# Two more weight slabs as seven-product pairs, scatter units between the halves of the last product, and uneven parts of the final store

**Profiler page.** The page is one execution under the profiler, slowest core; times in us unless marked ns, Lnnn a source line. Parts: engine busy times, 40 slices in busy tenths (PEclk is TensorE's granted clock), DMA queues, the critical chain, the costliest instruction groups (busy, mean ns, idle before and its releaser), DMA issues.

```text
span 1899.0 us, 22343 instructions
## 1 busy us (share of the span) xinstructions
PE 1777.8 (94%) x9262; PEld 1053.6 (55%) x9262; DVE 651.9 (34%) x1328; ACT 376.9 (20%) x853; POOL 330.0 (17%) x193
## 2 busy tenths in 40 slices
PE   6999999999999988788799999999999998888887
PEld 3595567999634333233266755689995343333323
DVE  2853354565411211111158433435643111121103
ACT  3223334101301010010132242340112110101002
POOL 2520006953100000000035100276610000000000
PEclk9999999999999999999999999999999999999999
DMA  9525152425999999999992244214378999999996
GB/s 386 202 92 223 66 221 80 178 89 211 363 419 427 428 427 428 428 428 428 405 392 100 89 183 177 100 45 177 134 293 342 428 428 428 427 428 426 428 429 269
DMA packets 55717, 553.19 MB, mean 291 GB/s; under 512 B 6080, under 2 KB 10560, under 8 KB 13632
## 3 DMA queue, kind: packets, MB, share of 16 engines
q1 hardware_dynamic: 51840, 549.13, 70.0%
q10 hardware_dynamic: 3776, 2.62, 0.4%
HBM read 547.54 MB, written 4.19 MB: 291 GB/s over the span
## 4 chain that ended last, share of the span: by engine, by line
PE 67%; DMA 30%; DVE 2%; issue 1%; SPq 0%; ACT 0%; DVEq 0%
PE psum L1403 17%; PE psum L1644 14%; DMA ring<-in_w_up 9%; DMA dense<-in_w_down 8%; PE psum L1152 8%; DMA ring<-in_w_gate 8%; PE psum L1154 7%; DMA dense<-in_w_gate 4%; PE psum L1161 4%; PE psum L471 2%; PE psum L1322 2%; PE psum L1111 2%; PE psum L1242 1%; PE psum L1606 1%; PE psum L1498 1%; DMA ring<-in_w_in 1%
## 5 line engine op out<-in xcount | busy, mean ns | idle before, releaser
L1644 PE MATMUL psum<-ring,dense 128*64 128x512 f32 x992 | 223.5, 595 | 34.0 <-DMA ring<-in_w_gate 19.0
L1644 PE MATMUL psum<-dense 128*64 128x512 f32 x704 | 159.2, 596 | 22.6 <-DMA dense<-in_w_gate 16.8
L1644 PEld LDWEIGHTS psum<-ring,dense 128*64 128x64 f32 x992 | 71.0, 137 | 177.3 <-issue 144.5
L1152 PE MATMUL psum<-hT,ring 128*128 128x384 f32 x464 | 153.4, 488 | 0.0
L2513 DVE TENSOR_TENSOR state<-state,psum 128x512 f32<-128x512 f32 x32 | 22.0, 689 | 369.7 <-PE psum L1644 331.7
L888 POOL TENSOR_TENSOR tmp<-square 128x384 f32<-128x384 f32 x5 | 5.0, 997 | 817.8 <-ACT square L1780 817.8
L1154 PE MATMUL psum<-ring,hT 128*128 128x512 f32 x288 | 126.5, 594 | 0.0
L1152 PEld LDWEIGHTS psum<-hT,ring 128*128 128x128 f32 x464 | 87.5, 190 | 60.8 <-issue 1.4
L1644 PEld LDWEIGHTS psum<-dense 128*64 128x64 f32 x704 | 50.5, 137 | 125.6 <-issue 92.2
L2088 ACT ACTIVATE kcT<-psum 32x512 f32<-32x512 f32 x60 | 35.2, 587 | 421.0 <-PE psum L1644 420.6
L2550 DVE COPY decays<-psum 16x512 f32<-16x512 f32 x60 | 41.3, 689 | 218.1 <-PE psum L1644 217.7
(11 more groups left out here) (329 smaller groups left out, 2725.1 us busy)
## 6 DMA issues: line engine op xcount, KB each, us to landing
ring<-in_w_in SPq DMA_DIRECT2D x60, 1024.0 KB, 10.4
dense<-in_w_gate SPq DMA_DIRECT2D x30, 2048.0 KB, 36.8
ring<-in_w_up SPq DMA_DIRECT2D x30, 2048.0 KB, 37.4
ring<-in_w_gate SPq DMA_DIRECT2D x30, 2048.0 KB, 36.4
wide<-in_w_up SPq DMA_DIRECT2D x22, 2048.0 KB, 37.9
dense<-in_w_down SPq DMA_DIRECT2D x20, 2048.0 KB, 40.3
ring<-in_w_mod SPq DMA_DIRECT2D x38, 1024.0 KB, 8.6
ring<-in_w_down SPq DMA_DIRECT2D x18, 2048.0 KB, 39.3
```

The lines of the kernel that those rows point to most:

```text
L1152: last = M.matmul(psum[:, bank, 0:T], ring[:, n % RING, k, cols], hT[:, k, :], start=k == 0, stop=k == KD - 1)
L1644: last = M.matmul(psum[HALF * half:HALF * (half + 1), bank, :], lhsT(k), SPARE_BLOCKS[2 * kk + half] if spare else w[:, kk, half * SLAB:(h ...
```

**Starting point.**

| | before |
|---|---|
| median of 3 runs | 1902.43 us (1901.15 to 1903.16) |
| the profiled execution | 1900.78 us |
| its span in the profile | 1899.0 us |
| mean granted TensorE clock | 0.999 |
| PE busy | 1777.8 us (94%) |
| DVE, ACT, POOL busy | 651.9, 376.9, 330.0 us |
| DMA moved | 553.19 MB, 291 GB/s over the span |

**Task.**

```python
for l in range(DEPTH):                       # DEPTH = 2, for the prompt and for the sample
    h = rmsnorm(x, norm_mix[l]) * (1 + m[1]) + m[0]          # m: modulation, a product with w_mod
    aq, ak, av, bq, bk, bv, cq, ck, cv, cg, gates = split(h @ w_in[l])   # ck times 64 ** -0.5
    aq, ak = rope(aq), rope(ak)                              # the sample's tokens only
    a_o = diff_output(diff_attention(aq, ak + cache, av + cache, lam), diff_norm[l])
    b_o = softmax or neighbourhood attention(bq, bk, bv, cache, na_rpb[l])
    c_o = retention_output(bidirectional_retention(cq, ck, cv, ...), cg, ret_norm[l])
    x = x + m[2] * (sum of sigmoid(gates) * branch products) @ w_out[l]
    h = rmsnorm(x, norm_ffn[l]) * (1 + m[4]) + m[3]
    x = x + m[5] * expert_choice_ffn(h, 16 experts)          # gate, up and down products of 1024 x 1024
y = rmsnorm(x)
```

**Patch.** The pair form is used for slabs 1 (ak) and 6 (cq, ck) as well, so a layer has eight pairs in place of four. The two pairs of slab 1 run ahead of the attention, after groups 0 to 3 and 8, and their sums are made by VectorE between its rotations; the weight slab orders change with it. GpSimd adds the neighbourhood window in four parts per bias, one bias earlier and one later. ck's scale becomes a step of its own on ScalarE. Attention a is filled with six pairs, attention b with what is left, some groups split over two steps. In the experts' end, two of the last quad's eight scatter units run between the halves of the last product's second part, and the final store is cut 1, 2, 2 and 3 chunks in place of 2, 2, 2, 2.

```diff
+Y_PARTS = [slice(0, 1), slice(1, 3), slice(3, 5), slice(5, KD)]
+SCATTERED_BETWEEN = 2
-FIRST_PAIRED, LAST_PAIRED = 3, 4
-Z_PAIRS = [(slab, p) for slab in (FIRST_PAIRED, LAST_PAIRED) for p in range(2)]
+PAIRED = {1: 12, 3: 4, 4: 16, 6: 20}
+Z_PAIRS = [(slab, p) for slab in PAIRED for p in range(2)]
+PAIRS_AHEAD = 2
...
-        ROTATED = [AQ + c for c in range(4)] + [AK + c for c in range(4)]
+        ROTATED = [AQ + c for c in range(4)] + [AK + c for c in (0, 2, 1, 3)]
...
+            banks = S + TR[1:] if i < PAIRS_AHEAD else Z_PAIR_BANKS
+            a, b, c = [banks[(i + n) % 3] for n in range(3)]
...
-        Z_FIRST = 11
+        Z_AHEAD = [0, 1, 2, 3, 8, 9, 10]
-        MODS_IN_A = 3
+        MODS_IN_A = 2
...
-            return [[("pair", l, i), ("half", l, i)][h:h + 1] for i in range(len(Z_PAIRS)) for h in range(2)] + [[("z", l, 19 + t)] for t in range(3)] + [
-                [("mod", l, m[0]), ("mod", l, m[1])], [("modT", l, m[0]), ("mod", l, m[2])], [("modT", l, m[1]), ("modT", l, m[2])]]
+            steps = [[("pair", l, i), ("half", l, i)][h:h + 1] for i in range(PAIRS_AHEAD, len(Z_PAIRS)) for h in range(2)]
+            return steps + [[("mod", l, m[0]), ("mod", l, m[1])], [("modT", l, m[0]), ("modT", l, m[1]), ("z", l, 19)]]
...
-            steps = [[("norm", l, t), ("z", l, 22 + t)] for t in range(4)] + [[("z", l, 26)], [("z", l, 27)]]
-            steps += [[("z", l, 28), ("mod", l, m[3]), ("mod", l, m[4])], [("z", l, 29)], [("z", l, 30)], [("modT", l, m[3]), ("mod", l, m[5])],
-                      [("z", l, 31)], [("z", l, 32)]]
+            steps = [[("norm", l, 0), ("z", l, 20)], [("norm", l, 1), ("z", l, 21)], [("norm", l, 2), ("z", l, 26)], [("norm", l, 3), ("begun", l, 27)],
+                     [("rest", l, 27), ("mod", l, m[2])], [("modT", l, m[2]), ("begun", l, 28)], [("rest", l, 28), ("mod", l, m[3])],
+                     [("modT", l, m[3]), ("z", l, 29)], [("mod", l, m[4]), ("begun", l, 30)], [("rest", l, 30), ("modT", l, m[4]), ("mod", l, m[5])],
+                     [("modT", l, m[5]), ("z", l, 31)]]
...
-        SLABS = [FIRST_SLABS[l] + [("w_in", j) for j in range(1, 6)] + [("mod", j) for j in DENSE_MODS[l][0:MODS_IN_A]]
+        SLABS = [FIRST_SLABS[l] + [("w_in", j) for j in (2, 1, 3, 4, 6)] + [("mod", j) for j in DENSE_MODS[l][0:MODS_IN_A]]
...
GpSimd:
+                    def add_window(b):
+                        for part in range(4):
+                            rows = bias[b].rearrange("p h (r c) -> p (h r) c", c=GRID_W)[:, 8 * part:8 * (part + 1)]
+                            G.tensor_tensor(rows, rows, c_("window").unsqueeze(1).to_broadcast([P, 8, GRID_W]), ALU.add).then_inc(bias_ready, 1)
                     z_pair_weight_sums(0)
                     z_pair_weight_sums(1)
                     pool.wait_ge(const_in_sb, 32 + 16 * layer)
+                    pool.wait_ge(bias_in, at(bias_in, 32))
+                    add_window(0)
...
-                    for b in bias:
-                        rows = b.rearrange("p h (r c) -> p (h r) c", c=GRID_W)
-                        G.tensor_tensor(rows, rows, c_("window").unsqueeze(1).to_broadcast([P, 32, GRID_W]), ALU.add).then_inc(bias_ready, 1)
                     z_pair_weight_sums(2)
                     z_pair_weight_sums(3)
+                    add_window(1)
+                    for i in range(4, len(Z_PAIRS) - 1):
+                        z_pair_weight_sums(i)
+                    pool.wait_ge(bias_ready, at(bias_ready, 8))
+                    pool.wait_ge(chunk_ready, at(chunk_ready, 1))
+                    pool.wait_ge(lam_sum, at(lam_sum, 1))
+                    z_pair_weight_sums(len(Z_PAIRS) - 1)
...
TensorE:
-                    for g in range(Z_FIRST):
+                    for g in Z_AHEAD[0:5]:
+                        z_group(layer, g)
+                    for i in range(PAIRS_AHEAD):
+                        z_pair(layer, i)
+                        z_half(layer, i)
+                    for g in Z_AHEAD[5:]:
                         z_group(layer, g)
...
                             for k in range(KD):
+                                if k == KD // 2 and part:
+                                    scatter(QUADS - 1, range(SCATTERED_BETWEEN))
                                 if k == KD // 2:
                                     pe.wait_ge(last_rest[part], at(last_rest[part], 16))
...
                     last_down_product()
-                    scatter(QUADS - 1)
+                    scatter(QUADS - 1, range(SCATTERED_BETWEEN, KD))
...
ScalarE:
+                        if t in (5, 6):
+                            sc.wait_ge(z_pair_summed, at(z_pair_summed, 4 * len(Z_PAIRS)))
+                            A_.activation(zT[:, CK + t - 5, :], zT[:, CK + t - 5, :], ACT.Copy, scale=SCALE).then_inc(ck_scaled, 1)
...
VectorE:
-                    for c in range(8):
+                    def rotate(c):
...
+                    for c in range(4):
+                        rotate(c)
+                    for i in range(PAIRS_AHEAD):
+                        z_begin_sums(i)
+                        z_end_sums(i)
+                        dve.wait_ge(z_pair_summed, at(z_pair_summed, 4 * i + 4))
+                        rotate(4 + 2 * i)
+                        rotate(5 + 2 * i)
                     for n in range(UNITS):
                         row_max(n)
                         normalise(n)
-                        if n < 2 * len(Z_PAIRS):
-                            (z_begin_sums, z_end_sums)[n % 2](n // 2)
+                        (z_begin_sums, z_end_sums)[n % 2](PAIRS_AHEAD + n // 2)
...
-                    residual(QUADS - 1)
+                        residual(QUADS - 1, (range(SCATTERED_BETWEEN), range(SCATTERED_BETWEEN, KD))[part])
```

More of the change, by code:

```diff
@@ L262, in build @@
         Z_TOKEN_SUMS = [in_chunks(Z_TOKENS[:, n * 768:(n + 1) * 768], 4) for n in range(4)]
-        Z_WEIGHT_SUMS = [[in_chunks(dense[:, c * T + n * SLAB:c * T + (n + 1) * SLAB], 4) for n in range(3)] for c in (CG, CQ)]
+        Z_SUM_PLACES = [dense[:, c * T:c * T + 3 * SLAB] for c in (CG, CQ)] + [const[:, CONST_HEAD:CONST_HEAD + 3 * SLAB]]
+        Z_WEIGHT_SUMS = [[in_chunks(Z_SUM_PLACES[2 if i + 1 == len(Z_PAIRS) else i % 2][:, n * SLAB:(n + 1) * SLAB], 4) for n in range(3)]
+                         for i in range(len(Z_PAIRS))]
         z_first = square_mem[:, 0:TOKENS]
@@ L526, in build @@
         CHAIN_FILL = [chain_fill(l) for l in range(DEPTH)]
-        FILL = [x for l in range(DEPTH) for x in START_FILL[l] + [("z", l, g) for g in range(Z_FIRST)]
-                + [y for step in A_FILL[l] + B_FILL[l] for y in step if y[0] not in ("pair", "half")] + CHAIN_FILL[l]]
+        FILL = [x for l in range(DEPTH) for x in START_FILL[l] + [("z", l, g) for g in Z_AHEAD]
+                + [("z",) + y[1:] if y[0] == "rest" else y for step in A_FILL[l] + B_FILL[l] for y in step if y[0] not in ("pair", "half", "begun")] + CHAIN_FILL[l]]
         def f_of(kind, l, i):
@@ L870, in _ @@
                             load_expert(i)
-                for n in range(KD // 2):
+                for n, chunks in enumerate(Y_PARTS):
                     sp.wait_ge(y_ready, n + 1)
-                    sp.dma_start(y_out[:, 2 * n:2 * n + 2, :], hT[:, 2 * n:2 * n + 2, :]).then_inc(stored, 16)
-                sp.wait_ge(stored, 32 * DEPTH + 8 * KD)
+                    sp.dma_start(y_out[:, chunks, :], hT[:, chunks, :]).then_inc(stored, 16)
+                sp.wait_ge(stored, 32 * DEPTH + 16 * len(Y_PARTS))
                 sp.wait_ge(v_stored, 32 * DEPTH)
@@ L1133, in z_first_half, with z_begun, z_rest, z_group @@
                                      start=k == 0, stop=False)
-                    def z_group(l, g):
+                    def z_begun(l, g):
+                        z_group(l, g, range(KD // 2))
+                    def z_rest(l, g):
+                        z_group(l, g, range(KD // 2, KD))
+                    def z_group(l, g, chunks=range(KD)):
                         slab, j, kind = Z_GROUPS[g]
@@ L1140, in z_group @@
                             first_half_here(n)
-                        if g == 19:
-                            pe.wait_ge(z_pair_summed, at(z_pair_summed, 4 * len(Z_PAIRS)))
                         bank = bank_free(f)
                         cols = slice(j * P, (j + 1) * P)
-                        begun = g < BEGUN[l]
-                        for k in range(KD // 2 if begun else 0, KD):
+                        if g < BEGUN[l]:
+                            chunks = range(KD // 2, KD)
+                        for k in chunks:
                             if j == 0 and k == KD // 2:
@@ L1166, in z_weights @@
                         slab, p = Z_PAIRS[i]
-                        return [[z_weight_quarter(layer, slab, p, kh, nh) for nh in range(2)] for kh in range(2)], Z_WEIGHT_SUMS[p]
+                        return [[z_weight_quarter(layer, slab, p, kh, nh) for nh in range(2)] for kh in range(2)], Z_WEIGHT_SUMS[i]
```

(39 more changed lines are left out.)

40 lines of the change are left out of this document (22 added, 18 removed).

**Forecast.** It took TensorE, without a gap in the projection stage, as the bound, except where VectorE's rotations hold up the first scores: +0.5 us from both slabs, 0.6 us per layer and 0 to 0.4 us saved, 1901 us, range 1892 to 1908 us.

**After the run.** New time over old: 1.0083, so slower.

| | before | after |
|---|---|---|
| median | 1901.79 us (1900.39 to 1903.16) | 1917.55 us (1916.54 to 1918.99) |
| the profiled execution, its span | 1900.78, 1899.0 us | 1916.54, 1914.6 us |
| mean granted TensorE clock | 0.999 | 0.993 |
| PE, DVE, POOL busy | 1777.8, 651.9, 330.0 us | 1779.3, 689.6, 374.5 us |

The change makes the kernel slower: ratio 1.0083, 95% interval 1.0066 to 1.0101, about 15.8 us. The forecast was 1901 us in a range of 1892 to 1908 us.

The account below looks back on a forecast made before the run.

Parts of the forecast that it names:

- TensorE's work falls by 1 us per pair: Projection stage: a pair of ordinary groups costs 10.3 us on TensorE, in the seven-product form 9.3 us.
- The retention's slab saves its 2 us per layer: Projection stage: the retention slab's pairs save 2 us per layer, which should reach the end as TensorE has no gap.
- Scores 4.5 us later in layer 0: Ahead of layer 0's first scores: VectorE's added sums and GpSimd's moved weight sums delay them by 4.5 us.
- the row at 92.72 us: Layer 0's first scores: the next chain piece starts at 92.72 us, after VectorE ends the last rotated chunk at 92.1 us.
- At the same place in layer 1: Layer 1's first scores: no later than before, since GpSimd starts far sooner there.
- My strongest rival: Ahead of both layers' scores: VectorE and GpSimd delay each other, scores 8 us late each, 1913 us; no chance of its own.
- The sum: Whole kernel: keys' slab +4.5 us once, retention's slab -2 us per layer, scatter units and final store; about -1 us.
- The end: Experts' end: scatter units save some 0.6 us per layer, the final store 0 to 0.4 us; 1.2 to 1.6 us together.
- The scatter units: Last product: two units of 0.65 us fill its 0.51 us wait for its second half, saving some 0.6 us per layer.
- The uneven final store: End of the kernel: the final store gives 0 to 0.4 us.

**Why the prediction was wrong.**

The change makes two more weight slabs per layer in the seven-product form, moves two scatter units into the last product, and cuts the final store unevenly. I forecast 1901 us (about -1 us); it took 1917.55 against 1901.79 us.

**Main cause.** Two losses, each removed by itself. The first and larger: the keys' pairs (slab 1 in the seven-product form) stand ahead of the first attention scores, where VectorE's rotations share the time with GpSimd. They bring 4.1 us of sums to VectorE and 12 us of work to GpSimd in each layer, and VectorE's operations on SBUF go three times slower while GpSimd runs (5.33 us against 1.76 us for four products). With the keys' slab made by ordinary groups again the kernel took 1903.97 us, 13.6 us less. With most of GpSimd's sums and window add there cut to a few columns, and everything else as changed, it took 1898.36 us, and VectorE's 65 instructions in each layer's stretch fell from 52 and 55 us to 26 us. The eight rotations of a layer were as slow before the change: 43 us, and 44 and 43 us now, where eight of them at 2.6 us, the time of one without GpSimd beside it, make 21 us. But VectorE had 3.0 and 8.2 us of idle time among them then, and ended the last one 0.1 us ahead of the scores. The added sums, and the small operations that now run beside GpSimd (4.6 and 8.7 us, where they took 1.8 us), used up more than that. How much of the loss VectorE's added sums alone would make, without GpSimd's added work, no run shows. The second: in layer 0 the first gate slab's ring buffer was now that of slab 8, whose last group came at the very end of the fillers, so its load was issued at 279.09 us, when TensorE had 3.6 us of work left; it stood idle for 3.9 us. With that group made sooner the kernel took 1911.46 us, 6.1 us less. With both taken away it took 1897.44 us; the two add up, and what is left is a gain of 4.3 us.

**TensorE's work falls by 1 us per pair: right.** A pair takes 9.1 us in the chain against 10.3 us for two groups. From the first whole z group to the first scores, the kernel with the keys by groups takes 2.4 us longer in each layer than the one with GpSimd's work cut, and TensorE is busy all through both.

**"The retention's slab saves its 2 us per layer": the work is saved, the time is not.** The reason given was that TensorE has no gap. In the kernel with both losses removed TensorE works 2.2 and 2.1 us less between the first scores and the first gate group, but the stretch takes 185.0 and 182.3 us in place of 184.9 and 182.6: TensorE's idle time there grew from 0.3 us to 2.6 and 2.1 us. In the changed kernel layer 1's stretch is 0.8 us shorter. The 4.3 us that this kernel gains lie elsewhere: in its profiled execution 1.4 us ahead of the first scores, where half of the window add has moved out, and 2.2 us behind the first gate groups, of which the scatter units' new place is worth 0.8 us, less 0.9 us of a longer start. Where the rest comes from stays open.

**Scores 4.5 us later in layer 0: right in size, partly in mechanism.** The stretch from the first whole z group to the scores grew by 5.2 us. The mechanism named was 4 us of sums on VectorE and two more of GpSimd's weight sums beside its rotations. The sums are there (4.1 us). GpSimd's work in its new place cost 1.0 us on the rotations and 2.8 us on the small operations, which the forecast left out, and 2.9 us of it all went into VectorE's idle time. That the last rotation holds up the scores in the kernel before is right; they begin at 92.23 us, 0.1 us behind its end (the row at 92.72 us that the forecast named is the work behind them).

**"At the same place in layer 1": this step failed.** The forecast had layer 1's scores no later than before, as GpSimd would start far sooner there; they came 5.6 us later. GpSimd did start 12 us sooner against the z groups (its first weight sums 11 us behind the first whole group, not 23), but no sooner than in layer 0 (8 us behind), and this only put it beside the first rotations and the small operations: five of these, on one to eight columns, took 6.2 us, which had taken 1.1 us. The sums of pair 0 then stood behind the fourth rotation, and TensorE waited 6.7 us for them. With these sums ahead of that rotation, and GpSimd's work untouched, the stretch fell from 63.2 to 57.7 us, the length that it had before the change. My strongest rival ("late in both layers", 1913 us) came nearest, with 8 us per layer where 5.2 and 5.6 us were measured; I gave it too little weight because I took an earlier start for a harmless one.

**The first gate slab: a term that was missing.** The sum had none for the slab order, though the change rewrites it; it cost 6.1 us. Layer 0 has seven modulation slabs in its fillers; with two in place of three in the first lot, three in place of two come between slab 8 and the first gate slab, and in a ring of four that ties the gate slab to slab 8. This could be read off the diff. Layer 1 has six, and there was no wait there.

**The clock: not thought of.** Behind each wait TensorE works at the lower of its two levels for a while: eight products of a pair took 2.93 us in place of 1.46 us behind a wait of 4.6 us, and the gate group 8.24 us in place of 5.33 us. The windows view of the changed kernel around the second wait (after the stretch its length, busy time and count of PE, PEld, DVE, ACT and POOL, then the granted clock, the DMA share and GB/s):

```profile
1004.00:1012.00 8.00, 8.00 (x51) 8.00 (x51) 7.80 (x7) 6.53 (x21) 7.21 (x6) 1.00 0.33 137
1012.00:1019.00 7.00, 0.42 (x3) 0.13 (x1) 6.81 (x8) 0.00 (x0) 5.66 (x4) 0.79 0.00 1
1019.00:1021.00 2.00, 1.86 (x6) 1.87 (x7) 1.72 (x5) 0.00 (x0) 0.00 (x0) 0.50 0.00 0
1021.00:1023.00 2.00, 2.00 (x9) 2.00 (x8) 1.87 (x5) 0.33 (x1) 0.00 (x0) 0.54 0.00 0
1023.00:1026.00 3.00, 3.00 (x20) 3.00 (x20) 2.77 (x8) 0.00 (x0) 0.00 (x0) 1.00 0.03 5
```

The granted clock is 1.00 (2.4 GHz) up to the wait, falls within it (0.79 in the mean), is 0.50 (1.2 GHz) when work resumes at 1019.13 us, and 1.00 again from 1023 us on. Behind each of the three waits (4.6, 6.7 and 3.9 us) TensorE so took 2 to 3 us longer over the same work: 1.5 and 0.8 us on two products of pair 0, 1.9 us on the first two of pair 1, 2.9 us on the gate group. Only the last two count, some 4.8 us of the 15.8. The first, in layer 0, was hidden: TensorE ended pair 0 at 74.6 us and had to wait until 75.3 us for VectorE's first sum of it in any case. The Trainium skill, "TensorE: Matmul & The Clock Gate", section "What's actually happening", says that the array's clock is halved when TensorE has been idle and comes back with sustained work; this trace agrees, with the numbers above.

**The end: small, as forecast, but each term too large.** Alone on the kernel before it gave 0.8 us, inside the uncertainty, where 1.2 to 1.6 us was forecast. The scatter units save 0.4 us per layer, not 0.6: the wait that they fill was only 0.51 us. The uneven final store gains nothing that shows: from the final norm to the end it is 0.3 us longer in the changed kernel, and within 0.1 us of the kernel before in the two others looked at, that with the end alone and that with both losses removed.

What stays open: 1.2 us at the start, where the first norm's sums took 2.72 us for four products in place of 1.56 us. The kernels with the order of the last fillers or of the sums changed show it too, with 2.26 and 2.62 us, and that with GpSimd cut does not, with 1.56 us. But the kernel with the keys by groups took 1.68 us there, and 2.22 us with the order of the last fillers changed as well; and the kernel before with nothing but its end changed took 2.30 us. So it need not come from the change. These are single executions, and what makes it was not tried.

**What to carry to other kernels.**

A saving on the engine that has no gap is only worth something where the engines that feed it have slack. Before moving sums to VectorE and GpSimd, count each of VectorE's operations on SBUF in that stretch at the length of the GpSimd operation that will run beside it (here 1.2 to 1.45 us: three times the time alone for the rotations, seven times for operations on one column), small operations too, and do so for the new place of GpSimd's work, not for the old one. When a weight ring's order changes, write down for each load whose buffer it takes and when that one's last use is, layer by layer. A wait of TensorE can cost more than its length: two here, of 6.7 and 3.9 us, added 1.9 and 2.9 us by the half clock behind them, while a third, of 4.6 us, added nothing, as another engine was later still.

**What the runs showed of the hardware.**

VectorE waits for GpSimd by whole operations. An operation on a single column, 0.16 us alone, took 1.2 us beside GpSimd's weight sums of 1.3 us each; the pairs' sums, which read one input from PSUM, kept their 0.55 us. The Trainium skill, "SBUF — State Buffer", section "SBUF: two separate sides", has it that a VectorE operation with two inputs in SBUF and a GpSimd operation need the same pair of ports, and that whichever starts first holds it for its whole length. The traces agree that VectorE waits by whole operations, but the burden is uneven: with 128x512 operations back to back on GpSimd, nearly each of VectorE's on SBUF waits, and GpSimd's lengthen from 1.27 to at most 1.45 us.

How long VectorE waits follows from the size of GpSimd's operation. Two quadrant products of the kernel before, alike in all but their neighbour on GpSimd, a decay product of 128x512 and a window addition of 128x2048 (timelines of both engines):

```profile
75.10 1.37 DVE L2196 TENSOR_TENSOR tmp<-dense,const 32x256 f32<-32x256 f32 x1
74.87 1.33 POOL L935 TENSOR_TENSOR decays<-decays,state 128x512 f32<-128x512 f32 x1
...
76.51 4.63 DVE L2196 TENSOR_TENSOR tmp<-dense,const 32x256 f32<-32x256 f32 x1
76.16 4.69 POOL L939 TENSOR_TENSOR wide<-wide,const 128x2048 f32<-128x2048 f32 x1
```

Alone such a product takes 0.42 us. With the window add cut into four, two products beside its additions of 1.26 and 1.45 us took 1.45 and 1.39 us. So VectorE waits less for each operation, but more of its operations wait while the same window is added.
